# Row sums of the second attention from a column of ones in the value matrix

**Profile.** One profiled execution on the slowest core, in us unless ns is written; L12 is line 12 of the kernel. 1 busy time (PEld: TensorE's weight loads), 2 busy tenths in 40 slices (PEclk: granted clock), 3 DMA queues, 4 the chain that ended last, 5 costly groups with the idle time before them and its releaser, 6 DMA issues.

```text
span 2512.9 us, 35613 instructions
## 1 busy us (share of the span) xinstructions
PE 2459.4 (98%) x11970; PEld 2039.0 (81%) x11970; DVE 1691.4 (67%) x2889; ACT 1153.4 (46%) x2207; POOL 1469.0 (58%) x1157
## 2 busy tenths in 40 slices
PE   8999999999999999999999999889999999999999
PEld 6888888887888888887877887679888888888887
DVE  5337776188988879997267888767238445445988
ACT  6336663253333335445256666586234333333442
POOL 2133324456777769997426555374346666667986
PEclk9999999999999999999999999999999999999999
DMA  4254323213322246332223122220321222227342
GB/s 160 76 182 129 114 77 130 105 59 118 114 100 101 106 168 222 118 95 88 91 74 91 61 70 80 89 85 22 151 76 63 107 108 101 101 97 267 118 159 97
DMA packets 125045, 274.67 MB, mean 109 GB/s; under 512 B 11809, under 2 KB 33601, under 8 KB 124609
## 3 DMA queue, kind: packets, MB, share of 16 engines
q1 hardware_dynamic: 124864, 272.40, 31.7%
HBM read 198.42 MB, written 69.21 MB: 107 GB/s over the span
## 4 chain that ended last, share of the span: by engine, by line
PE 83%; DVE 5%; POOL 5%; issue 4%; ACT 2%; DMA 1%; SPq 0%; DVEq 0%; ACTq 0%; POOLq 0%
PE PS L794 9%; PE PS L1056 9%; PE PS L1058 9%; PE PS L1057 9%; PE PS L796 9%; PE PS L795 9%; PE PS L1092 4%; PE PS L1093 4%; PE PS L1094 4%; PE PS L1347 2%; PE PS L928 1%; PE PS L899 1%; PE PS L1327 1%; POOL Wl L3564 1%; POOL RG L3670 1%
## 5 line engine op out<-in xcount | busy, mean ns | idle before, releaser
L794 PE MATMUL PS<-Hh,Wl 128*128 128x512 f32 x1072 | 433.8, 405 | 13.6 <-DVE Hl L1489 9.4
L796 PE MATMUL PS<-Hh,Wh 128*128 128x512 f32 x1072 | 420.5, 392 | 0.0
L795 PE MATMUL PS<-Hl,Wh 128*128 128x512 f32 x1072 | 419.9, 392 | 0.0
L3564 POOL TENSOR_TENSOR Wl<-Wr,Wh 128x512 fp32r<-128x512 f32 (+1 forms) x158 | 210.1, 1351 | 331.7 <-ACT Wh L2600 331.5
L3670 POOL TENSOR_TENSOR RG<-SW,RG 128x512 fp32r<-128x512 f32 x120 | 184.1, 1534 | 212.2 <-ACT RG L2928 199.3
L3670 POOL TENSOR_TENSOR RG<-RW,RG 128x512 fp32r<-128x512 f32 x176 | 258.2, 1477 | 64.7 <-ACT RG L2928 63.5
L1058 PE MATMUL PS<-Hh,RG 128*128 128x512 f32 x640 | 249.0, 389 | 0.0
L1056 PE MATMUL PS<-Hh,RG 128*128 128x512 f32 x640 | 249.0, 389 | 0.0
L1057 PE MATMUL PS<-Hl,RG 128*128 128x512 f32 x640 | 249.0, 389 | 0.0
L794 PEld LDWEIGHTS PS<-Hh,Wl 128*128 128x128 f32 x1072 | 204.4, 191 | 52.9 <-POOL Wl L3564 11.2
L796 PEld LDWEIGHTS PS<-Hh,Wh 128*128 128x128 f32 x1072 | 202.2, 189 | 44.6
(11 more groups left out here) (449 smaller groups left out, 6064.4 us busy)
## 6 DMA issues: line engine op xcount, KB each, us to landing
hgscr<-GB SPq DMA_DIRECT2D x98, 256.0 KB, 2.0
RW<-in_wg SPq DMA_DIRECT2D x44, 512.0 KB, 3.7
RW<-in_wu SPq DMA_DIRECT2D x44, 512.0 KB, 4.6
R<-in_wd SPq DMA_DIRECT2D x40, 512.0 KB, 3.8
Wr<-in_wi SPq DMA_DIRECT2D x27, 512.0 KB, 3.5
Hl<-hgscr SPq DMA_DIRECT2D x16, 768.0 KB, 7.1
hgscr<-acc SPq DMA_DIRECT2D x36, 256.0 KB, 2.0
HC<-hgscr SPq DMA_DIRECT2D x12, 768.0 KB, 6.2
```

The lines of the kernel that those rows point to most:

```text
L794: pe.matmul(ps(b), k.Wl[:, s, wc], xh[:, kx, sl], start=kk == 0, stop=False)
L795: pe.matmul(ps(b), k.Wh[:, s, wc], xl[:, kx, sl], start=False, stop=False)
L796: i = pe.matmul(ps(b), k.Wh[:, s, wc], xh[:, kx, sl], start=False, stop=kk == nk - 1)
L3564: i = pool.tensor_tensor(k.Wl[:, s, c], k.Wr[:, s, c], k.Wh[:, s, c].bitcast(F32), ALU.subtract)
```

**Old kernel.**

| what | value |
|---|---|
| median time of 3 runs | 2513.49 us (2511.2 to 2515.81) |
| time of the profiled execution | 2514.26 us |
| its span | 2512.9 us |
| TensorE (PE) busy | 2459.4 us, 98% of the span |
| VectorE (DVE) busy | 1691.4 us, 67% |
| ScalarE (ACT) busy | 1153.4 us, 46% |
| GpSimd (POOL) busy | 1469.0 us, 58% |
| value products, line 1347, in the chain that ended last | 2% of the span |

**Reference program.**

```python
def indexed_sparse_attention(q, k, v, iq, ik, iw, rel_bias):
    # q [B,S,H,Dh]; k, v [B,S,Dh] shared over heads
    def block(i):                       # 128 queries
        ...
        _, idx = lax.top_k(score, topk)
        valid = idx < limit[None, :, None]
        kg = jax.vmap(lambda kb, ib: kb[ib])(k, idx)
        vg = jax.vmap(lambda vb, ib: vb[ib])(v, idx)
        logits = jnp.einsum('bthd,btkd->bhtk', qb, kg).astype(jnp.float32) * dh ** -0.5
        logits = logits + bias
        logits = jnp.where(valid[:, None], logits, -jnp.inf)
        p = jax.nn.softmax(logits, axis=-1)
        return jnp.einsum('bhtk,btkd->bthd', p.astype(v.dtype), vg)
```

**Patch.** The value matrix gets a 65th column, set to ones once by VectorE. The value product takes these 65 columns instead of the 64 columns twice, so that the 65th column of its result is the row sum of the exponentials. ScalarE's exponential no longer gathers a sum. VectorE takes the reciprocal from the bank after the value product, instead of from the gathered sum after the exponential. The tile of the gathered sums is gone.

```diff
--- before.py
+++ after.py
@@ -441,7 +441,7 @@
     k.SGP, at = put("SGP", [128, 2, T], at)
 
     k.KS, at = put("KS", [128, T], base, F32R)
-    k.VA, at = put("VA", [128, 8, 64], at)
+    k.VA, at = put("VA", [128, 8, 65], at)
     k.SC, at = put("SC", [128, 4224], at)
     k.IW, at = put("IW", [128, 8, 4], at)
     late = at
@@ -492,7 +492,6 @@
     k.PP2, at = put("PP2", [128, 3, T], at)
     k.QS, at = put("QS", [128, 2, 512], tail)
     k.mn2, at = put("mn2", [128, 64], at)
-    k.sx2, at = put("sx2", [128, 64], at)
     k.rx2, at = put("rx2", [128, 64], at)
     k.one, _ = put("one", [128, 1], late + 64 * T + 384)
     k.rt_both = k.PS[:, 512 * 5:512 * 5 + 384].rearrange("p (h n) -> p h n", h=2)[:, :, 0:64]
@@ -1342,9 +1341,10 @@
                 pe.wait_ge(*at("att_pt", 2, r))
                 if i > 3:
                     pe.wait_ge(*at("att_ptv", 2, r))
+                if r == 0:
+                    pe.wait_ge(*at("va_one"))
                 for c in range(i + 1):
-                    v = k.VA[:, c, :].rearrange("p (a n) -> p a n", a=1).to_broadcast([128, 2, 64])
-                    m = pe.matmul(ps(b, 128), k.PT2[:, r % 2, 128 * c:128 * c + 128], v, start=c == 0, stop=c == i)
+                    m = pe.matmul(ps(b, 65), k.PT2[:, r % 2, 128 * c:128 * c + 128], k.VA[:, c, :], start=c == 0, stop=c == i)
                 m.then_inc(*up(("full", b), "att_o", 2, r))
             yield
 
@@ -2503,8 +2503,6 @@
             if 2 <= s <= n + 1:
                 r = s - 2
                 h, i = ATT2[r]
-                dve.wait_ge(*at("att_exp", 2, r))
-                dve.reciprocal(k.rx2[:, r:r + 1], k.sx2[:, r:r + 1]).then_inc(*up("att_rec", "att_rec", 2, r))
                 if i > 3:
                     w = 128 * (i + 1) - 512
                     dve.wait_ge(*at("att_t", 2, r))
@@ -2514,6 +2512,7 @@
                 h, i = ATT2[r]
                 b = k.out_bank(r)
                 dve.wait_ge(*at("att_o", 2, r))
+                dve.reciprocal(k.rx2[:, r:r + 1], k.PS[:, 512 * b + 64:512 * b + 65]).then_inc(*up("att_rec", "att_rec", 2, r))
                 dve.wait_ge(*at("att_rec", 2, r))
                 if r == 0:
                     dve.wait_ge(*at("b_stored", 3))
@@ -2544,6 +2543,7 @@
     for i in range(2, 5):
         bg2.add(chosen(i))
     dve.memset(k.one[:, :], 1.0).then_inc(*up("mask", "one"))
+    dve.memset(k.VA[:, :, 64:65], 1.0).then_inc(*up("mask", "va_one"))
     bank.of, bank.n = (1, 0), 0
     for t in range(8):
         if t == EARLY:
@@ -2836,8 +2836,12 @@
                 h, i = steps[s]
                 W = 128 * (i + 1)
                 act.wait_ge(*at("att_max", a, s))
-                act.activation(PP[:, s % 3, 0:W], PP[:, s % 3, 0:W], ACT.Exp, bias=mn[:, s:s + 1], scale=-1.0,
-                               accum_out=sx[:, s:s + 1]).then_inc(*up("att_exp", "att_exp", a, s))
+                if sx is None:
+                    act.activation(PP[:, s % 3, 0:W], PP[:, s % 3, 0:W], ACT.Exp, bias=mn[:, s:s + 1], scale=-1.0).then_inc(
+                        *up("att_exp", "att_exp", a, s))
+                else:
+                    act.activation(PP[:, s % 3, 0:W], PP[:, s % 3, 0:W], ACT.Exp, bias=mn[:, s:s + 1], scale=-1.0,
+                                   accum_out=sx[:, s:s + 1]).then_inc(*up("att_exp", "att_exp", a, s))
             yield
 
     def squares(c):
@@ -3309,7 +3313,7 @@
 
     def values():
         act.wait_ge(*at("va"))
-        act.activation(k.VA[:, :, :], ps(2).rearrange("p (i n) -> p i n", i=8), ACT.Copy).then_inc(*up(("free", 2), "va_out"))
+        act.activation(k.VA[:, :, 0:64], ps(2).rearrange("p (i n) -> p i n", i=8), ACT.Copy).then_inc(*up(("free", 2), "va_out"))
 
     use()
     walk(8, 2, {1: c_cast}, tick)
@@ -3470,7 +3474,7 @@
 
     def attention2():
         n = len(ATT2)
-        gen = attention(2, ATT2, k.PP2, k.PT2, k.mn2, k.sx2)
+        gen = attention(2, ATT2, k.PP2, k.PT2, k.mn2, None)
         for s in range(n + 6):
             if s < n:
                 h, i = ATT2[s]
```

**Predicted.** TensorE was taken to pace most of the second attention, with ScalarE fuller early. Columns 0 to 2 us and accumulator reads 2 to 3 gained, reciprocal 1 to 2 given back: 2 us less, 2511.5 us, between 2505.5 and 2517.5.

**Effect.** The kernel needs nearly the same time, 0.15% more.

The changed kernel took 2516.9 us (median of 22 runs, 2512.63 to 2526.17) against 2513.77 us for the kernel before beside it: ratio 1.0015, 95% interval 1.0009 to 1.0021. It is slower, by 2 to 5 us. Executions of one kernel spread over 6 us and more (the kernel before 2510.09 to 2516.63 us), so only medians carry a difference of this size.

What follows compares the result with a forecast made beforehand.

Steps and rivals of the forecast that it cites:

- the 0.2% that got most of its chance: Whole kernel: the time stays within 0.2% of the kernel before, chance 0.61; faster by over 0.2% got 0.23.
- The reciprocal stays, 158 ns a step: Second attention, VectorE: the reciprocal moves behind the value product, into slack late, delaying score reductions early; 1 to 2 us given back.
- The accumulator reads of ScalarE: Second attention: 62 reads of 190 ns go, 11.8 us; ceiling 6 us in the first half of steps, counted 2 to 3.
- Half the columns: Second attention, value products, 128 to 65 columns: the weight load keeps records about 113 ns apart; gain 0 to 2 us.
- The way to the other side: Second attention: the reciprocal lies open in some 40 early and middle steps, giving about 2519 us; the clock could add.
- the 6.3 us named there: Early and middle steps of the second attention: 40 x 0.158 us of reciprocal lying open.
- the chance of 0.16: Whole kernel: chance given to the changed kernel being slower, beyond the 0.2% band.
- The clock: Second attention, TensorE: could add to the loss, having averaged 0.94 where TensorE was least busy, 23.01 us of 30; no size.

**Why the prediction was wrong.**

The main cause of the slowdown is the reciprocal's new place. VectorE takes it after the value product and must finish it before it can scale that product. With the reciprocals left out, and everything else of the change in place, the ratio to the kernel before fell from 1.0015 to 0.9995, a difference of about 5 us (0.0020 x 2513); with products kept 130 columns wide it fell from 1.0011 to 1.0001, about 2.5 us. By the intervals of the four ratios each difference is uncertain by some 3 us. Both are upper bounds for the move, since leaving the reciprocals out also saves the little that they cost in the kernel before (VectorE's turn of an early step was 0.73 us there, 0.87 us in the changed kernel, and 0.67 us without reciprocals). Moving them alone in the kernel before cost about 2 us, by an interval that just touches zero.

Each change of place costs only 0.13 us: in the kernel before, the scaling started 0.07 us after a reciprocal that belonged to another step; in the changed kernel it starts 0.20 us after its own. But it occurs 64 times, and VectorE is in the loop of the early steps. Four rows show it, from the first score product of the attention to the first product of the output projection behind it (length in us; busy us of TensorE, its weight loads, VectorE, ScalarE and GpSimd; granted clock; DMA share; GB/s). They are the kernel before, the same with only the reciprocal moved, the changed kernel, and the changed kernel without reciprocals.

```profile
1612.64:1780.30 167.66, 153.52 (x1155) 140.33 (x1156) 116.01 (x341) 114.74 (x260) 82.22 (x91) 0.99 0.17 54
```

```profile
1613.06:1781.83 168.77, 153.52 (x1156) 140.44 (x1156) 122.20 (x341) 115.12 (x260) 82.70 (x91) 0.99 0.17 54
```

```profile
1613.08:1781.80 168.72, 154.14 (x1155) 141.62 (x1156) 123.26 (x341) 109.33 (x196) 83.11 (x91) 0.98 0.17 54
```

```profile
1612.82:1778.74 165.92, 153.95 (x1156) 141.15 (x1156) 112.19 (x277) 109.21 (x196) 82.12 (x91) 0.98 0.17 55
```

With the reciprocal moved and nothing else, TensorE is busy as long as before (153.52 us) at the same granted clock (0.99); VectorE is busy 6.19 us more, and the stretch is 1.11 us longer. Without reciprocals VectorE is busy 3.82 us less than in the kernel before, and the stretch is 1.74 us shorter, at a lower clock. What grew is ScalarE's wait for the row minimum that VectorE makes for its exponential (us in all, times, longest; the kernel before, then the changed kernel):

```profile
ACT PP L2839 <- DVE mn L2500: 16.3, 19, 2.3
```

```profile
ACT PP L2840 <- DVE mn L2500: 18.6, 20, 2.3
```

It was 15.6 to 16.6 us in the four kernels whose reciprocal is early or missing, and 17.8 to 18.7 us in the four in which it follows the value product.

The measured 2516.9 us lies inside the range that the prediction gave, and the change within the 0.2% that got most of its chance; its sum, though, pointed to 2 us less, and 3 us more came. Two terms of the sum failed, the gain from the accumulator reads and the price of the reciprocal. Of its steps:

- **"The reciprocal stays, 158 ns a step", and its move gives back 1 to 2 us.** This step priced the instruction, which did stay (166 ns), and not its dependence. In the kernel before it cost VectorE 0.07 us of each turn, since the next instruction ran into it; the changed one exposes 0.20 us. Putting the reciprocal late in the kernel before, and nothing else, lengthened the attention by 1.1 us in its profiled execution (167.66 to 168.77) and gave a ratio of 1.0007 (0.9998 to 1.0016), about 2 us, the upper end of the term; in the full change, with its narrow products, it was worth up to the 5 us above. The Trainium skill, page "VectorE: DVE Perf Modes", section "Two Vector instructions with no wait between them", says that a held instruction of VectorE starts only when every earlier one has finished, and gives a rule for which are held. The early scaling was not held: it started 0.07 us behind a reciprocal of 0.16 us.
- **The accumulator reads of ScalarE, 11.8 us, give 2 to 3 us.** This step failed outright. The reads went, and brought nothing that the runs could measure: without the late reciprocal and without narrow products the ratio was 1.0001 (0.9992 to 1.0010), which leaves them at most 2 us; and with the reciprocal late and the products wide, leaving the reads out went with a ratio of 1.0011 instead of 1.0007. ScalarE was the fuller engine in the early stretch (25.97 us of 30 from 1650 to 1680 us), but the work of a step goes from TensorE to VectorE, to ScalarE and back to TensorE, so that a fuller engine is not yet the one that ends the wait. Its busy time in the attention fell by 5.4 us (114.74 to 109.33), and all of that became waiting: 2.3 us more for VectorE, as above, and 3.1 us more for TensorE's transposes in front of its copies out of the bank (the kernel before, then the changed kernel; without reciprocals and with wide products it was 33.0 us as well):

```profile
ACT PT L2834 <- PE PS L1327: 29.7, 33, 2.3
```

```profile
ACT PT L2834 <- PE PS L1326: 32.8, 34, 2.4
```

- **Half the columns give 0 to 2 us, since the weight load sets the spacing.** Right, at the lower end: with the products halved alone the kernel took 2513.7 us, a ratio of 0.9999 (0.9990 to 1.0007). A product of 16 records held TensorE 1.79 us before the next transposes (first fence, the kernel before) and 1.74 us after (second fence, the changed kernel), 3 ns a record, 1.8 us over 576:

```profile
1772.41 1.95 PE L1347 MATMUL PS<-VA,PT 128*128 128x128 f32 x16
1774.20 1.04 PE L1327 MATMUL PS<-mats,PP 128*128 128x128 f32 x8
```

```profile
1773.60 1.90 PE L1347 MATMUL PS<-VA,PT 128*128 128x65 f32 x16
1775.34 1.04 PE L1326 MATMUL PS<-mats,PP 128*128 128x128 f32 x8
```

  By the Trainium skill, page "TensorE: Matmul & The Clock Gate", section "LDWEIGHTS (loading the stationary operand)", a load takes its columns divided by 1.2, in ns; for 128 columns that is an estimate of 107 ns. The trace agrees, by the spacing of the records: 1.74 us / 16 is 109 ns.
- **The way to the other side: the reciprocal lies open, and the clock adds to it.** This is what happened, in a smaller size than the 6.3 us named there (which would give 2519.8 us, not 2519). The time did not pass the 0.2% for which the chance of 0.16 stood, so it is the sum that leaned to the wrong side.
- **The clock.** Behind the attention of the changed kernel TensorE idled 0.67 us instead of 0.47, and its clock was at 0.50 from 1782 to 1784 us; that cost about 1.6 us in this execution (the products lay 1.50 us behind those of the kernel before at the start of the projection, and 3.08 us at the thirty-first: 1790.30 against 1787.22). In the one profiled execution of each other kernel, with wide products, with narrow ones in the kernel before, and without reciprocals, the clock there stayed at 1.00. It is not the main cost: with the products of the last eight steps 130 columns wide it stayed at 1.00 as well, and the ratio was still 1.0015. Nor do single executions say much of the clock: from 1150 to 1158 us, where the two kernels are the same, it was 1.00 in the kernel before and 0.79 in the changed one.

The executions, not only the profiled ones, can be sorted by the granted clock that each had on the mean; here are those at the two commonest values. Times are means in us, with the number of executions; the first five kernels ran together on one chip, the next three on another, the changed kernel in a set of its own.

| kernel | at 0.997 | at 0.998 |
|---|---|---|
| before | 2514.4 (6) | 2513.9 (10) |
| before, products halved | 2514.0 (3) | 2513.0 (5) |
| before, reciprocal moved | 2516.2 (3) | 2514.9 (5) |
| change, products wide | 2516.7 (4) | 2515.6 (6) |
| change, last eight steps wide | 2516.8 (3) | 2515.1 (2) |
| before, other chip | 2514.9 (10) | 2513.8 (5) |
| change, no reciprocal | 2514.8 (2) | 2512.5 (6) |
| change, products wide, no reciprocal | 2514.6 (3) | 2513.5 (7) |
| change | 2516.7 (14) | 2514.5 (1) |

At the same clock every kernel with the late reciprocal took longer than the others, the changed kernel by some 2 us at 0.997. The rest of its loss, about 1 us, goes with a lower clock: 0.9965 on the mean of its 22 runs, against 0.9984 and 0.9978 for the kernel before on the two chips.

What stays open: the change took more than 2520 us in 3 of its 22 runs, with a mean granted clock of 0.992 to 0.995, and with only the last eight steps widened again in 3 of 11; the five other kernels that were tried went no higher than 2517.61 us in 55 runs. Narrow products together with the late reciprocal thus seem to let the clock fall more in some executions, but no profiled execution caught one, so where it falls then was not seen. Also, the change with wide products lost about 2.8 us by its medians, and only 0.5 us of that is in the attention of its profiled execution (167.66 to 168.15), which was one of its faster runs. Single executions of one kernel lie several us apart, so the stretches show where a cost acts, and only the medians its size.

**What to carry to other kernels.**

Price a small instruction by what it adds to its engine's turn, not by its duration: an independent one can half vanish behind its neighbour (0.07 us of 0.16), and the same instruction with a consumer right behind it held VectorE for 0.20 us before that consumer started. When a value is taken from a later place, look at how many instructions lie between it and its first use; here one step of distance was worth more (about 2 us with nothing else changed) than 64 reads of an accumulator (nothing measurable). An engine that is nearly full, as ScalarE was with 25.97 us of 30, need not be the one whose relief shortens the loop.

**What the runs showed of the hardware that was not expected.**

The columns of the short products cost almost nothing and saved almost nothing: 130, 128 and 65 columns kept the spacing at 0.11 us. The clock of TensorE fell to 0.50 after two idle waits (0.58 and 0.67 us) that were only 0.2 us longer each than in the kernel before; with 128 or 130 columns in front of the same waits it stayed at 1.00, in one profiled execution of each kernel. In the 14 us from 16 us behind the first score product, a granted clock of 0.76 instead of the 0.88 of the kernel before stood in the changed kernel as well as in the fastest one, that without reciprocals (columns as in the rows above; the changed kernel first):

```profile
1629.08:1643.08 14.00, 9.58 (x56) 8.73 (x54) 9.23 (x35) 10.96 (x26) 9.47 (x12) 0.76 0.27 87
```

```profile
1628.82:1642.82 14.00, 10.64 (x66) 9.58 (x65) 8.22 (x31) 11.81 (x30) 9.50 (x12) 0.76 0.27 90
```

so a low clock by itself says little until one sees whether TensorE's work ends anything there: in the same 14 us at the same clock the first did 56 records and the second 66, as many as the kernel before at 0.88.
